# Every second block of a weight stream sent by GpSimd's queue from the 97th on

**Profile.** How to read it: one execution, slowest core, us unless ns; L and a number is a source line. 1 busy time by engine, 2 the same in 40 slices (tenths; PEclk the granted TensorE clock), 3 DMA queues, 4 the chain that set the end, 5 groups by cost and what they waited for, 6 DMA issues and landing times.

```text
span 499.1 us, 7229 instructions; the slowest of 8 cores (497.0 to 499.1 us)
## 1 busy us (share of the span) xinstructions
PE 460.5 (92%) x3034; PEld 275.9 (55%) x3034; DVE 146.2 (29%) x231; ACT 147.2 (29%) x245; POOL 18.7 (4%) x19
## 2 busy tenths in 40 slices
PE   1999999999999997999999979999998999998764
PEld 0857572663556554766665628888887333332222
DVE  2546505933331245342221471000100111020012
ACT  4544627413322152332221252423324000011013
POOL 5000000090000000000000000000000000000000
PEclk9999999999999998999999999999999999999998
DMA  8999999999999999999999999999999999999981
GB/s 232 343 331 324 318 338 327 329 327 337 326 317 344 327 326 331 324 339 323 337 315 336 325 332 328 330 334 313 340 331 337 317 342 327 322 336 341 321 299 61
DMA packets 44647, 159.59 MB, mean 320 GB/s; under 512 B 5268, under 2 KB 5526, under 8 KB 44616
## 3 DMA queue, kind: packets, MB, share of 16 engines
q1 hardware_dynamic: 44456, 158.86, 97.0%
q10 hardware_dynamic: 160, 0.28, 0.1%
HBM read 158.58 MB, written 0.54 MB: 319 GB/s over the span
## 4 chain that ended last, share of the span: by engine, by line
PE 76%; DMA 12%; DVE 6%; ACT 3%; issue 2%; SPq 0%; DVEq 0%; ACTq 0%
PE bank L818 28%; PE bank L808 12%; PE bank L809 11%; DMA raw<-in_w_stream 11%; PE bank L810 11%; PE bank L944 6%; PE bank L888 2%; PE bank L978 2%; DMA cols_sb<-in_cols 1%; ACT k_swap L1219 1%; DVE slot L1319 1%; PE bank L951 1%; DVE slot L1313 1%; ACT slot L1126 1%; PE bank L1015 1%
## 5 line engine op out<-in xcount | busy, mean ns | idle before, releaser
L818 PE MATMUL bank<-raw,h 128*64 128x512 f32 x256 | 118.8, 603 | 0.8 <-ACT t_ga L1173 0.8
L819 PE MATMUL bank<-raw,h 128*64 128x512 f32 x256 | 118.8, 603 | 0.0
L818 PEld LDWEIGHTS bank<-raw,h 128*64 128x64 f32 x256 | 32.4, 138 | 60.5 <-issue 58.8
L808 PE MATMUL bank<-slot,slot 128*128 128x512 f32 x128 | 52.4, 409 | 13.0 <-DVE slot L1319 13.0
L809 PE MATMUL bank<-slot,slot 128*128 128x512 f32 x128 | 50.5, 395 | 0.0
L1313 DVE SCALAR_TENSOR_TENSOR slot<-raw,cols_sb,slot 128x512 fp32r<-128x512 f32 x48 | 34.8, 767 | 53.1 <-ACT slot L1121 53.1
L810 PE MATMUL bank<-slot,slot 128*128 128x512 f32 x128 | 50.3, 393 | 0.0
L1319 DVE TENSOR_TENSOR slot<-raw,slot 128x1024 fp32r<-128x1024 f32 x24 | 30.7, 1279 | 60.2 <-ACT slot L1126 59.7
L1121 ACT ACTIVATE slot<-raw,cols_sb 128x512 fp32r<-128x512 f32 x48 | 32.0, 715 | 53.0 <-PE bank L810 46.9
L818 PE MATMUL bank<-raw,x_f 128*64 128x256 f32 (+1 forms) x96 | 33.2, 463 | 10.7 <-DMA raw<-in_w_stream 10.5
L808 PEld LDWEIGHTS bank<-slot,slot 128*128 128x128 f32 x128 | 24.4, 191 | 29.2 <-issue 22.8
(11 more groups left out here) (166 smaller groups left out, 601.6 us busy)
## 6 DMA issues: line engine op xcount, KB each, us to landing
raw<-in_w_stream SPq DMA_DIRECT2D x292, 512.0 KB, 19.0
raw<-in_x_t SPq DMA_DIRECT2D x8, 512.0 KB, 15.0
x_row<-in_x_tok SPq DMA_DIRECT2D x1, 512.0 KB, 6.5
turn_sb<-in_c_turn SPq DMA_DIRECT2D x2, 128.0 KB, 16.0
table<-bias_row SPq DMA_DIRECT2D x8, 32.0 KB, 12.3
out<-ple SPq DMA_DIRECT2D x1, 256.0 KB, 2.4
out<-ple ACTq DMA_DIRECT2D x1, 256.0 KB, 2.9
onehot<-in_c_onehot SPq DMA_DIRECT2D x1, 66.0 KB
```

Source lines behind the costliest of these rows:

```text
L808: pe.matmul(acc, st_hi, mv_hi, start=first, stop=False)
L818: pe.matmul(acc[0:OWN, :], st, left, start=first, stop=last)
L819: return pe.matmul(acc[OWN:P, :], st, right, start=first, stop=last)
```

**Timings so far.**

- time, median of 3 runs: 498.02 us (497.11 to 498.19)
- span of the profiled execution, slowest core: 499.1 us
- spans of the 8 cores: 497.0 to 499.1 us
- PE (TensorE matmul) busy: 460.5 us, 92%
- DVE / ACT busy: 146.2 us / 147.2 us
- POOL (GpSimd) busy: 18.7 us
- moved by DMA: 159.59 MB, mean 320 GB/s

**Reference program.**

```python
h = rms_norm(x, g_mix[i])
q_a, k_a, v_a, z_a, q_b, k_b, v_b, z_b, g_a, g_b = jnp.split(h @ w_in[i], split_at, axis=-1)
y_a = moba_attention(q_a, k_a, v_a, rel_bias) * jax.nn.silu(z_a)     # block-sparse attention
y_b = retention(q_b, k_b, v_b) * jax.nn.silu(z_b)                    # chunkwise decay
merged = sigmoid(g_a) * (y_a @ w_a[i]) + sigmoid(g_b) * (y_b @ w_b[i])
x = x + merged @ w_out[i]
x = x + sigmoid(rms_norm(x, g_ple[i]) @ w_ple_gate[i]) * (p[i] @ w_ple_proj[i])
return rms_norm(x, g_final)
```

**Patch.** After block 96 of the sending order (`FROM_POOL`), blocks 97, 99, 101, ... are sent by GpSimd and the others by SyncE. The wait for the slot moves along with the block, into a function that both engines use. Blocks sent by SyncE keep the semaphore of their slot. Those sent by GpSimd take one of ten semaphores in turn, and GpSimd waits for the landing of the block ten of its blocks earlier before it sends the next one on the same semaphore. GpSimd's loop stands behind its work on the decay tables.

```diff
@@ -308,6 +308,10
@@ -308,6 +308,10 @@
 
 PLAN = make_plan()
 QUEUE = queue_order(PLAN)
+
+FROM_POOL = 96
+QUEUED = [e[1] for e in QUEUE if e[0] in BLOCKS]
+POOL_SENDS = set(QUEUED[FROM_POOL::2])
 STREAM = [e for e in PLAN if e[0] in BLOCKS]
 WEIGHTS = [e for e in STREAM if e[0] != "xT"]
 
@@ -404,8 +408,21 @@
 
 LANDS, HIGHS = share_slots()
 
-LANDINGS = {s: 1 + sum(LANDS[t][0] == LANDS[s][0] for t in before) for before, s in
-            ((order[:i], s) for order in [[e[1] for e in QUEUE if e[0] in BLOCKS]] for i, s in enumerate(order))}
+POOL_RING = 10
+POOL_ORDER = {s: j for j, s in enumerate(s for s in QUEUED if s in POOL_SENDS)}
+
+
+def landings():
+
+    count, out = {}, {}
+    for s in QUEUED:
+        if s not in POOL_SENDS:
+            slot = LANDS[s][0]
+            count[slot] = out[s] = count.get(slot, 0) + 1
+    return out
+
+
+LANDINGS = landings()
 
 
 def own_positions(core):
@@ -585,7 +602,8 @@
         def sem(name):
             return ctx.enter_context(nc.semaphore(name))
 
-        raw_landed = {slot: sem(f"raw_landed{slot}") for slot in sorted({slot for slot, _ in LANDS.values()})}
+        raw_landed = {slot: sem(f"raw_landed{slot}") for slot in sorted({LANDS[s][0] for s in LANDINGS})}
+        pool_landed = [sem(f"pool_landed{j}") for j in range(POOL_RING)]
         gains_landed, row_landed, own_turned = sem("gains_landed"), sem("row_landed"), sem("own_turned")
         eyes_made, bias_in_landed, turn_landed = sem("eyes_made"), sem("bias_in_landed"), sem("turn_landed")
         gap_made, table_landed, rows_landed = sem("gap_made"), sem("table_landed"), sem("rows_landed")
@@ -643,6 +661,9 @@
             return raw[LANDS[s][0]][:, :]
 
         def landing(s):
+            if s in POOL_SENDS:
+                j = POOL_ORDER[s]
+                return pool_landed[j % POOL_RING], 16 * (j // POOL_RING + 1)
             return raw_landed[LANDS[s][0]], 16 * LANDINGS[s]
 
         def raw_wait(eng, s):
@@ -706,43 +727,44 @@
         def pA_part(weights, kt, b):
             return weights[:, SEEN[kt] + b * P:SEEN[kt] + (b + 1) * P]
 
+        def slot_empty(eng, former):
+            if former is None:
+                return
+            kind, i = former
+            if kind == "step":
+                eng.wait_ge(step_done, i + 1)
+            elif kind == "scores_a":
+                eng.wait_ge(scores_a_done, i + 1)
+            elif kind == "ctx":
+                eng.wait_ge(ctx_done, 2 * (i + 1))
+            elif kind == "turn_a":
+                eng.wait_ge(p_a_turned, i)
+            elif kind == "x_rms":
+                eng.wait_ge(x_mean_done, 1)
+            elif kind == "unit_turn":
+                eng.wait_ge(unit_turned, i)
+            elif kind == "k_sum":
+                eng.wait_ge(k_rotated, i)
+            elif kind == "queries":
+                eng.wait_ge(scores_b_done, PAIRS)
+                eng.wait_ge(step_done, W_OF["fold", KT - 1] + 1)
+            else:
+                eng.wait_ge(lo_ready, SPLIT_OF[kind, i] + 1)
+
+        def send_block(eng, e):
+            kind, s = e[:2]
+            slot_empty(eng, LANDS[s][1])
+            src = x_t[e[2]] if kind == "xT" else w_stream[W_OF[(kind,) + e[2:]]]
+            semaphore, _ = landing(s)
+            eng.dma_start(raw_of(s), src).then_inc(semaphore, 16)
+
         @block.sync
         def _(sp):
-            def slot_empty(former):
-                if former is None:
-                    return
-                kind, i = former
-                if kind == "step":
-                    sp.wait_ge(step_done, i + 1)
-                elif kind == "scores_a":
-                    sp.wait_ge(scores_a_done, i + 1)
-                elif kind == "ctx":
-                    sp.wait_ge(ctx_done, 2 * (i + 1))
-                elif kind == "turn_a":
-                    sp.wait_ge(p_a_turned, i)
-                elif kind == "x_rms":
-                    sp.wait_ge(x_mean_done, 1)
-                elif kind == "unit_turn":
-                    sp.wait_ge(unit_turned, i)
-                elif kind == "k_sum":
-                    sp.wait_ge(k_rotated, i)
-                elif kind == "queries":
-                    sp.wait_ge(scores_b_done, PAIRS)
-                    sp.wait_ge(step_done, W_OF["fold", KT - 1] + 1)
-                else:
-                    sp.wait_ge(lo_ready, SPLIT_OF[kind, i] + 1)
-
             for e in QUEUE:
                 kind = e[0]
                 if kind in BLOCKS:
-                    s = e[1]
-                    slot_empty(LANDS[s][1])
-                    if kind == "xT":
-                        src = x_t[e[2]]
-                    else:
-                        src = w_stream[W_OF[(kind,) + e[2:]]]
-                    semaphore, _ = landing(s)
-                    sp.dma_start(raw_of(s), src).then_inc(semaphore, 16)
+                    if e[1] not in POOL_SENDS:
+                        send_block(sp, e)
                 elif kind == "load":
                     what = e[1]
                     if what == "gains":
@@ -801,6 +823,12 @@
                         pool.wait_ge(decay_scaled, 2 * pair + 1)
                     pool.tensor_tensor(decay[:, pair, :], decay[:, pair, :], inv_x[:, :], ALU.mult
                                        ).then_inc(decay_scaled, 1)
+            for e in QUEUE:
+                if e[0] in BLOCKS and e[1] in POOL_SENDS:
+                    j = POOL_ORDER[e[1]]
+                    if j >= POOL_RING:
+                        pool.wait_ge(pool_landed[j % POOL_RING], 16 * (j // POOL_RING))
+                    send_block(pool, e)
 
         @block.tensor
         def _(pe):
```

**Outcome.** New time over old: 1.0143, so slower.

| | before | changed |
|---|---|---|
| time, median of 3 runs | 498.02 us (497.11 to 498.19) | 504.79 us (504.00 to 506.94) |
| ratio changed / before | | 1.0143, 95% interval 1.0104 to 1.0181 |
| profiled execution, time of its own | | 504.79 us |
| profiled execution, slowest core's span | 499.1 us | 503.1 us |
| spans of the 8 cores there | 497.0 to 499.1 us | 494.0 to 503.1 us |

The kernel is slower by 6.8 us, 1.4%. In the three runs the slowest core needed 503.1, 505.2 and 502.3 us, and the fastest 494.0, 494.1 and 497.4 us: the cores, which ended within 2.1 us of each other in the profile of before, now end up to 11 us apart, and the metric is the slowest.

A forecast was written before the change was run, and what follows sets the result against it. The weight stream through sixteen full DMA engines was taken as the bound, nearly balanced with TensorE. With no byte removed, 498.0 plus 0 minus 0 gave about 498.0 us, 8 times in 10 between 489 and 509 us.

The forecast's parts named there:

- GpSimd had the time: From block 97 on, GpSimd, idle after its early work, has 3.2 us for each of the 102 blocks it issues.
- the rows it names: Four stages between 120 and 480 us, read as DMA share 1.00 at 328 to 335 GB/s.
- A markedly faster stream: Higher rate at full share if packets of two queues overlap; 2% gives 6.5 us, cap near 10.5 us; faster 0.37.
- the stream ends when it did: Likeliest case for the weight stream: same engines serve both queues, so 498.0 plus 0 minus 0, about 498.0 us.
- twelve blocks in flight hide a later start of one: In the stream from block 97 on, some twelve blocks under way at once cover a late issue, at no cost.
- The rival: Slow side: GpSimd's blocks cost engines more, or TensorE waits for the next block in order; near 508 us; slower 0.38.
- dearer blocks: Slow side, first mechanism: blocks on GpSimd's queue cost the DMA engines more each; 3% on 325 us if so.
- one queue overtaking the other: Slow side, second mechanism: TensorE waits for the next block in order during a full stage; also priced at 3%.
- 3% of 325 us: Slow-side price on the streaming left from block 97 on, ending the kernel near 508 us.
- slower and faster: Chances for kernel time: slower by over 0.2% 0.38, faster by over 0.2% 0.37, within 0.2% 0.25.

**Why the prediction was wrong.**

**What was right.** The sixteen DMA engines are the bound and serve both queues at one rate: per MB both queues took 0.60% of the engines' span, from 120 to 280 us core 2 moved 330 GB/s before and after, and no byte was dearer on GpSimd's queue. GpSimd had the time: it issued a block in 0.53 us. The working has a small slip without effect: the rows it names read 329 to 335 GB/s and not 328. A markedly faster stream, the way to gain that I named, did not come.

**What failed.** The step was "the stream ends when it did", drawn from a full DMA share and from "twelve blocks in flight hide a later start of one". It put the cost of the change at 0 us and with it TensorE's wait for blocks; the runs showed a wait of 2.4 to 5.7 us on every core and a stream that ended 4.5 us later on the slowest. The step took a full share for a sufficient condition. A consumer that uses blocks in a fixed order needs the right block, not the right number of bytes. When GpSimd sent its first block, twelve SyncE blocks were in flight and two more were still to be issued, all of them wanted before GpSimd's. GpSimd's first blocks found a queue of their own with nothing in it and landed 9.9 us after issue in the median of 140 to 200 us, and SyncE's took 25.5 us instead of 18.9 us. The Trainium skill says, in "DMA: Bandwidth & Descriptors", section "Queues, rings and completion order", that each DMA engine round-robins between the queue rows that it has work for; the two landing times agree with that.

**The main cause** is this overtaking. TensorE waited 2.4 to 5.7 us at 160 to 200 us, where it had waited for no block before, and on all eight cores for the last SyncE blocks ahead of GpSimd's first, the 94th to the 96th; the 96th landed 13.7 us later than before on core 2. Its mean granted clock from 160 to 180 us was down to as little as 0.81 (core 3). So it was 4.3 to 9.6 us late at the attention's value steps, which had begun at some 306 us. Late slots then left the DMA engines with nothing to carry for about 7.2 us on the slowest core (share 0.94 at 280 to 300 us, 0.85 at 360 to 400 us), of which a slightly higher rate at full share won back a part; its stream ended 4.5 us later and its span was 4.2 us longer. With GpSimd's queue used up to the 192nd block, and for only ten blocks after it, the loss was there all the same (value steps at 315.7 us, share 0.85, median span up 3.7 us); with the queue used only from the 193rd block on, the lateness and the gap were gone (306.2 us, share 1.00) and 1.3 us of loss in the median span was left. When GpSimd's first block was held until the last SyncE block ahead of it had landed, the loss in the median span fell from 5.3 to 2.8 us, and the slowest core from 503.4 to 504.1 us down to 499.2 to 500.2 us (496.9 us before), all on cores with a mean granted clock of 0.97 or more. So the takeover is shown to cost about half of the loss. The other half stays open in part: in that run TensorE still waited for blocks, now GpSimd's, for 4.0 to 6.0 us at 140 to 220 us, and no run removed these waits.

**The rival** that I put on the slow side named two mechanisms at once: dearer blocks, which did not occur, and one queue overtaking the other, which did. I priced them as a rate lost, 3% of 325 us and 508 us, when the price is another: how late TensorE becomes in a full stage, and how many free slots there are to absorb it. And I gave slower and faster the same weight, 0.38 and 0.37, although the profile of before showed TensorE busy for all of the 60 us from 120 to 180 us, with no room for any wait. The measured 504.79 us was inside the range, 489 to 509 us, but 498.0 us as the likeliest case was not what this profile said.

**The spread between cores** was not thought of at all. The cores lost unequally in one execution: core 6 waited 2.5 us at the takeover and ended at 494.0 us, core 2 waited 5.7 us and ended at 503.1 us. The wait alone does not settle it, as core 7 waited 5.6 us and ended at 498.9 us. When both kernels were run again side by side, the median of the cores lost 5.3 us and the slowest core, which counts, about 7 us (503.4 and 504.1 us against 496.9 us).

**What to carry to other kernels.**

A full DMA share bounds the bytes, not their order. When blocks that are used in a fixed order are split between two queues, ask what is in flight on the first when the second sets in: here the newcomer's blocks landed after 9.9 us and the older ones after 25.5 us. Look for the stage in which the consumer has no slack, and remember that time lost there comes back later as free slots that are missing. A wait for the last older block before the second queue sets in took back half of the loss here, and setting in at the 193rd block left 1.3 us of it; but no split of the stream that was run was faster than one queue beyond the noise, and one queue filled the DMA engines by itself (97.0% of the span).

**What the runs showed that was not expected.**

- Three waits of TensorE of 0.9, 1.8 and 2.9 us within 8 us went with a mean granted clock of 0.91 over the 60 us around them (before: 1.00 on that core), so they cost more than themselves. The levels are 1.2 and 2.4 GHz; 0.91 is a mean of both, and from 178 to 184 us the clock stood at the lower. With GpSimd's first block held until the last older block had landed, one core waited 6.0 us in six waits of at most 1.6 us and kept a clock of 1.00.
- With one queue, an issue by SyncE took 1.33 us in the median and every block landed 16.6 to 20.2 us later (140 to 200 us, core 2); with the second queue in use, SyncE's issues took 0.33 us in most stretches. At 400 to 440 us blocks on core 2 then took 22.7 and 22.8 us in the median to land on the two queues, against 18.9 us before. So more was in flight with two queues. The rate at a full share on core 2 was the same from 120 to 280 us (330 GB/s) and about 1% higher later: 333 against 330 GB/s at 300 to 360 us, 335 against 331 GB/s at 400 to 480 us. Whether that comes from the second queue or from other cores that had nothing to fetch at the time was not tested.
- Spread came with the loss, but not only with it. In runs with at least six cores whose mean granted clock was 0.97 or more, these lay 1.9 us apart before (median of the runs), 9.1 us in the first set of runs of the changed kernel and 5.0 and 5.6 us in two later ones, and 1.8 to 4.7 us with GpSimd's first block held. With a single block sent by GpSimd nothing was lost, and yet they lay 3.5 and 4.7 us apart.
